# Attention output of two blocks transposed and copied together, in the bank of the transposed probabilities

## The edit

The third group's blocks go in the order of remainders 0, 1, 4, 5, 8, 9, 12, 13, 2, 3, and so on. Two blocks of adjacent remainders are transposed in one step of four transposes, into the unused columns of `bPT`, and copied by one instruction of 512 elements that writes two adjacent elements at a time. The step comes at every second block, later in the iteration. `attm` has a third buffer, over a part of `smask`. Semaphore counts of `b_attn` are halved.

```diff
-    for _r in sorted(range(_dil), key=lambda r: (r % 4, r) if _dil == 16 else r):
+    for _r in sorted(range(_dil), key=lambda r: (r % 4 // 2, r // 4, r % 2) if _dil == 16 else (r, 0, 0)):
...
-        attm = [at(f"attm{i}", 59.375 + 0.5 * i, 256) for i in range(2)]
+        attm = [at(f"attm{i}", kb, 256) for i, kb in enumerate((59.375, 59.875, 52.5))]
...
-        bO65, bAT = bOB[:, 0:260], bfv(bOB)[:, 768:1024]
+        bO65 = bOB[:, 0:260]
+        bAT = bfv(bPT).rearrange("p (h two i) -> p h two i", h=4, two=2)[:, :, 0, :]
...  pt
+                if ix >= G2 + 4:
+                    e.wait_ge(sg["b_attn"], q * 8 + (ix - G2 - 4) // 2 + 1)
...  pv
-                if ix >= G2 + 2:
-                    e.wait_ge(sg["b_attn"], q * 16 + ix - G2 - 1)
...  attn_tr
-                k = q * 16 + ix - G2
-                e.wait_ge(sg["b_attm"], k + 1)
-                e.wait_ge(sg["b_fold"], q * 32 + min(ix + 2, NBLK) - G1)
+                k = (q * 16 + ix - G2) // 2
+                e.wait_ge(sg["b_attm"], 2 * k + 2)
+                e.wait_ge(sg["b_ptcopy"], N0 + min(ix + 3, NBLK))
                 if ix > G2:
                     e.wait_ge(sg["b_attn"], k)
-                for j in range(2):
-                    ins = e.transpose(bAT[:, j * 128:(j + 1) * 128], attm[ix % 2][:, j * 128:(j + 1) * 128], identb[:])
+                for par in range(2):
+                    for j in range(2):
+                        ins = e.transpose(bAT[:, 2 * par + j, :], attm[(ix + par) % 3][:, j * 128:(j + 1) * 128], identb[:])
...  the loop of TensorE
                 scores(ix)
                 if ix + 1 < NBLK:
                     transp(ix + 1)
-                if ix - 3 >= G2:
-                    attn_tr(ix - 3)
...
                 pe_c(e, q, 2 * ix)
+                if ix - 4 >= G2 and ix % 2 == 0:
+                    attn_tr(ix - 4)
                 if ix >= 1:
                     pt(ix - 1)
...
-            attn_tr(NBLK - 3)
+            attn_tr(NBLK - 4)
             pt(NBLK - 1)
             pe_c(e, q, T_TAIL)
             pv(NBLK - 1)
             pe_c(e, q, T_TAIL + 1)
             attn_tr(NBLK - 2)
-            attn_tr(NBLK - 1)
...  attn_copy of ScalarE
-                e.wait_ge(sg["b_attr"], q * 16 + ix - G2 + 1)
-                e.activation(out=AT3.rearrange("p j (i d) -> p j d i", d=16)[:, :, r_, :],
-                             in_=bAT.rearrange("p (j i) -> p j i", j=2), func=AF.Copy).then_inc(sg["b_attn"], 1)
+                e.wait_ge(sg["b_attr"], q * 8 + (ix - G2) // 2 + 1)
+                e.wait_ge(sg["b_ptcopy"], N0 + min(ix + 4, NBLK))
+                e.activation(out=AT3.rearrange("p j (i d) -> p j i d", d=16)[:, :, :, r_:r_ + 2],
+                             in_=bAT.rearrange("p (d j) i -> p j i d", d=2), func=AF.Copy).then_inc(sg["b_attn"], 1)
...  the loop of ScalarE
                 if 2 * ix in YT_AT[q]:
                     act_c(e, q, 2 * ix)
-                if ix - 3 >= G2:
-                    attn_copy(ix - 3)
...
                     evac(ix + 3)
...
+                if ix - 4 >= G2 and ix % 2 == 0:
+                    attn_copy(ix - 4)
                 act_c(e, q, 2 * ix + 1)
-            attn_copy(NBLK - 3)
+            attn_copy(NBLK - 4)
             act_c(e, q, T_TAIL)
             act_c(e, q, T_TAIL + 1)
             attn_copy(NBLK - 2)
-            attn_copy(NBLK - 1)
...  divide
-                if ix >= G2 + 2:
-                    e.wait_ge(sg["b_attr"], k - 1)
-                e.tensor_tensor(out=heads(attm[ix % 2][:]), in0=O3[:, :, 0:64], in1=den[:].unsqueeze(2).to_broadcast([128, 4, 64]),
+                if ix >= G2 + 3:
+                    e.wait_ge(sg["b_attr"], q * 8 + (ix - G2 - 3) // 2 + 1)
+                e.tensor_tensor(out=heads(attm[ix % 3][:]), in0=O3[:, :, 0:64], in1=den[:].unsqueeze(2).to_broadcast([128, 4, 64]),
```

More of the change, by code:

```diff
@@ L1298, in pool_d @@
                     load_dp(e, dp)
-            e.wait_ge(sg["b_attn"], 16 * (q + 1))
+            e.wait_ge(sg["b_attn"], 8 * (q + 1))
             e.dma_start(out=wos[:], in_=wout).then_inc(sg["wos_in"], 16)
@@ L1502, in sp_gains @@
         def sp_gains(e):
-            e.wait_ge(sg["b_attn"], 32)
+            e.wait_ge(sg["b_attn"], 16)
             e.dma_start(out=gain1[:], in_=gains[1:2, :].partition_broadcast(128)).then_inc(sg["gains_in"], 16)
```

## The computation

```python
for gi, (window, dilation) in enumerate(((128, 1), (512, 4), (2048, 16))):
    o_g, lse_g = dilated_group_attention(q[:, :, sl], k[:, :, sl], v[:, :, sl], window, dilation)
alpha = softmax(stack(lses), axis=0)
attn = sum(alpha[..., None] * outs, axis=0).reshape(B, S, 256)
ssm_out = s5_branch(u, ...)
merged = gate0 * (attn @ w_attn_out) + gate1 * ssm_out
x = x + merged @ w_out
x = x + (silu(h2 @ w_ffn_gate) * (h2 @ w_ffn_up)) @ w_ffn_down   # h2 = rmsnorm(x)
return rmsnorm(x, norm_final_g)
```

## Baseline

| | |
|---|---|
| measured, median of 3 | 2169.56 us (2169.13 to 2397.72) |
| profiled execution | 2161.52 us, span 2160.0 us |
| TensorE busy | 1973.8 us (91%) |
| VectorE busy | 956.1 us (44%) |
| ScalarE busy | 904.1 us (42%) |
| `attn_copy`, first to last start | 338.5 to 974.4 us |
| 875 to 900 us: PE, DVE, ACT busy of 25 us | 22.04, 20.37, 19.64 |
| 925 to 950 us | 20.28, 15.63, 21.14 |
| 950 to 975 us | 9.72, 11.36, 13.17 |

### One profiled run, no edit

One profiled execution on the slowest core, in us unless ns is written; L12 is line 12 of the kernel. 1 busy time (PEld: TensorE's weight loads), 2 busy tenths in 40 slices (PEclk: granted clock), 3 DMA queues, 4 the chain that ended last, 5 costly groups with the idle time before them and its releaser, 6 DMA issues.

```text
span 2160.0 us, 37358 instructions; the slowest of 8 cores (2146.1 to 2160.0 us)
## 1 busy us (share of the span) xinstructions
PE 1973.8 (91%) x11880; PEld 1040.1 (48%) x11880; DVE 956.1 (44%) x1986; ACT 904.1 (42%) x1752; POOL 354.5 (16%) x644
## 2 busy tenths in 40 slices
PE   4888658799999999869999998999999999999998
PEld 2555446544444667644444444444444444444443
DVE  5984647645554547854454322232323222222322
ACT  4666537725444655773243232232424242323311
POOL 1555635400001235640000200000000000000000
PEclk9999879899999999989999999999999999999999
DMA  6526457662333333675234792111111202020201
GB/s 182 144 72 146 119 144 209 159 125 89 117 127 100 98 88 110 163 159 117 79 117 111 147 196 78 46 69 49 59 59 39 78 20 98 20 98 16 82 1 59
DMA packets 81132, 215.50 MB, mean 100 GB/s; under 512 B 15408, under 2 KB 37168, under 8 KB 76720
## 3 DMA queue, kind: packets, MB, share of 16 engines
q1 hardware_dynamic: 73600, 166.45, 23.6%
q0 software_dynamic: 7344, 46.66, 12.9%
HBM read 205.48 MB, written 57.39 MB: 122 GB/s over the span
## 4 chain that ended last, share of the span: by engine, by line
PE 76%; DVE 6%; issue 5%; DMA 4%; ACT 4%; SPq 2%; POOL 1%; DVEq 0%; another core or an unknown queue 0%; ACTq 0%; POOLq 0%
PE bank L1666 14%; PE bank L1645 14%; PE bank L1650 14%; PE bank L1349 5%; PE bank L1354 5%; PE bank L1398 4%; PE bank L810 4%; PE bank L1375 2%; PE bank L1370 2%; PE bank L613 2%; PE bank L816 2%; PE bank L1365 1%; PE bank L859 1%; SPq L475 1%; DMA tab<-ssm_tab 1%
## 5 line engine op out<-in xcount | busy, mean ns | idle before, releaser
L1645 PE MATMUL bank<-h2fm,wgu 128*128 128x512 bf16 x1408 | 332.6, 379 | 1.2 <-DVE xres L1454 1.2
L1650 PE MATMUL bank<-h2fm,wgu 128*128 128x512 bf16 x1408 | 332.6, 379 | 0.0
L1623 DVE TENSOR_TENSOR actb<-silu,bank 128x512 bf16<-128x512 f32 x176 | 121.1, 688 | 426.0 <-PE bank L1650 412.3
L1666 PE MATMUL bank<-wd,actb 128*128 128x512 bf16 x1408 | 309.6, 380 | 0.0
L1585 ACT ACTIVATE silu<-bank 128x512 f32<-128x512 f32 x176 | 105.2, 598 | 407.1 <-PE bank L1645 405.7
L1645 PEld LDWEIGHTS bank<-h2fm,wgu 128*128 128x128 bf16 x1408 | 137.7, 98 | 167.5 <-issue 1.6
L1650 PEld LDWEIGHTS bank<-h2fm,wgu 128*128 128x128 bf16 x1408 | 137.8, 98 | 166.1
L1666 PEld LDWEIGHTS bank<-wd,actb 128*128 128x128 bf16 x1408 | 136.9, 98 | 160.2 <-issue 1.3
L810 PE MATMUL bank<-wg,h_fm 128*128 128x512 bf16 x768 | 193.1, 397 | 4.4 <-DMA wg<-wqkv 3.1
L960 ACT ACTIVATE prob<-bank,ob 128x256 bf16<-128x256 f32 (+1 forms) x384 | 136.9, 430 | 118.8 <-DVE ob L1053 93.7
L1510 ACT ACTIVATE junkf<-xr 128x1024 bf16<-128x1024 f32 x32 | 33.8, 1058 | 226.6 <-DVE xr L1603 226.6
(11 more groups left out here) (194 smaller groups left out, 2845.5 us busy)
## 6 DMA issues: line engine op xcount, KB each, us to landing
xst<-x SPq DMA_DIRECT2D x32, 512.0 KB, 6.7
xres<-x SPq DMA_DIRECT2D x32, 512.0 KB, 5.1
x1buf<-xres SPq DMA_DIRECT2D x32, 512.0 KB, 3.6
xf<-x1buf SPq DMA_DIRECT2D x32, 512.0 KB, 4.3
xr<-x1buf SPq DMA_DIRECT2D x32, 512.0 KB, 3.3
out<-xr SPq DMA_DIRECT2D x32, 512.0 KB, 2.6
maty<-ssm_mats SPq DMA_DIRECT2D x16, 896.0 KB, 6.3
dpw<-wdp POOLq DMA_DIRECT2D x8, 1664.0 KB, 14.9
```

The lines of the kernel that those rows point to most:

```text
L1623: e.tensor_tensor(out=AC3[:, c, :], in0=silu[m % 2][:], in1=banks[2 + m % 2][:, :], op=ALU.mult).then_inc(sg["f_act"], 1)
L1645: ins = e.matmul(banks[m % 2][:, :], lhsT=W[:, kc, cs], rhs=H2[:, kc, :], start=kc == 0, stop=kc == 7)
L1650: ins = e.matmul(banks[2 + m % 2][:, :], lhsT=W[:, 8 + kc, cs], rhs=H2[:, kc, :], start=kc == 0, stop=kc == 7)
L1666: ins = e.matmul(bF[k % 3][:, :], lhsT=AC3[:, c, i * 128:(i + 1) * 128], rhs=WDF[c][:, half * 512:(half + 1) * 512], start=c == 0, stop=c ...
```

## Measured

Run time stayed within half a per cent, down by 0.36%.

The changed kernel took 2160.07 us (median of 9; 2155.0 to 2390.0), the kernel before 2169.13 us (median of 9; 2162.66 to 2416.53). The ratio is 0.9964, 95% interval 0.9949 to 0.9978: 7.8 us faster, between 4.8 and 11.1 us (ratio times 2169.13). The highest times are of executions in which one die ran at a lower clock, which the comparison leaves out; the others spread over 6.3 us (2155.0 to 2161.34) and 6.9 us (2162.66 to 2169.56). That is nearly as much as the gain, so the place of the gain is read from the trace, over all eight cores.

A forecast was written before the change was run, and what follows sets the result against it. In the last sixteen attention blocks of each sequence no engine is full: TensorE waits for others and the blocks end in a serial tail. 2169.6 - 7 (loop) - 8 (tails) = about 2154 us, range 2140 to 2168.

The forecast's parts named there:

- The two waits vanish: TensorE, last sixteen attention blocks: waits for ScalarE's output copy (18.6 us) and VectorE's fold (15.6 us) should nearly vanish.
- In the loop ... I keep about a fifth, 7 us: Loop of the last sixteen blocks: of 34.2 us of waits removed, about a fifth, 7 us, was credited as gain.
- About 4 us less in this tail, and as much in the other: Serial end of each sequence: one copy for two blocks, the product free of it, saves about 4 us each, 8 us.
- The load ahead of the tail stays: Second sequence's end: the 16.96 us load before the three serial copies stays, only moving earlier with the loop.
- likeliest guess of 1.3 us: ScalarE's attention-output copy: 512 elements, written as two neighbours, take 0.6 to 2.5 us, likeliest about 1.3.
- The rival: Doubled copy takes 2.5 us; next probabilities wait 1.5 us in 14 pairs, 21 us, ending near 2175; no separate chance given.

## Afterwards

### Why the direction was right and the gain half of the forecast

The forecast was 2154 us, 15 us faster, within 2%; the measured gain is 7.8 us (4.8 to 11.1), on the same side, and the time, 2160.07 us, is inside the range of 2140 to 2168. The range says little, since four of the nine times of the kernel before lie in it too; the gain is the better test, and it is half of the forecast.

The outcome has one main cause on either side. The gain comes first from the shorter copy of the attention output, 16 copies of 637 ns in place of 32 of 1258: a short copy alone, put into the kernel before with bank, pairs and order untouched (379 ns each, tokens in block order), took 4.8 us off the third groups of both sequences, that is their last sixteen attention blocks up to the first gate matmul (201.1 to 196.3 us, mean over the cores), and 3.9 us off the kernel (0.2 to 7.8). The other bank, the pairs and the later place are worth about as much again, but TensorE's clock took most of that back: the whole change took 5.9 us off the third groups (to 195.2 us), and 9.7 us (to 191.4) when matmuls whose result nobody reads kept its clock up. That the rest has a worth of its own shows with the copy made long again in the changed kernel (2346 ns for a pair). The third groups took 201.1 us then and the kernel 1.0012 of the time before, but there too the clock fell; on the one core where it stayed up in blocks 36 to 44 they took 196.5 us. No run takes bank, pairs and place apart.

- **The two waits vanish: right.** The product of probabilities and values waited 18.6 us for the copy, the transposes 15.6 us for the fold; 3.8 and 1.3 us are left of them. But they were no measure of the gain: some 27 us came back as longer waits for the copies of q and k, of the probabilities and of the state-space branch.
- **"In the loop ... I keep about a fifth, 7 us": this term failed.** From block 32 to the last weight the loop gave 0.3 us, from two opposite parts. The last blocks, 42 to 47, gave 3.7 us: there the copy had stood between ScalarE's softmax and its next evictions (blocks 45 to 46 of the second sequence went from 4.39 to 3.62 us, to 3.70 with the short copy alone, and to 3.58 with a long copy in the new place). But blocks 32 to 42 took 3.3 us more. Their pace comes from VectorE: its copy of the transposed q and k starts 7.38 us behind block 36's weight before (906.26 less 898.88 on core 5) and 7.30 us after (all cores: 7.3 to 7.4 and 7.1 to 7.3), so a TensorE that waits less before it only waits longer at it. Its waits became one pause of 2.33 us, and behind it the clock was granted at 0.50: eight matmuls took 1.90 us in place of 1.07. In blocks 36 to 44 the clock fell once over all eight cores before and 26 times after. With 20 idle matmuls in two such pauses of each sequence the clock stayed at 1.00 and the third groups took 191.4 us, 3.8 less. The Trainium skill (TensorE: Matmul & The Clock Gate, section "HAM oscillation — how this bites in real kernels") tells of a kernel whose waits for DMA between groups of matmuls lower the clock, so that each group begins slow; these traces agree, with 1.90 against 1.07 us, behind a wait for VectorE.
- **"About 4 us less in this tail, and as much in the other": right in kind, too large.** From the last weight to the first gate matmul it is 8.1 and 8.2 us before and 5.3 and 5.4 after, 5.5 us for both instead of 8. The three copies left the chain, but the other steps of the last two blocks (transposes, product, fold, division) stay in series. Either cure does most of it: with a long copy in the new bank the end took 5.5 and 5.6 us, with a short copy in the old bank 6.3 and 6.4.
- **The load ahead of the tail stays: right, and it took some of the gain.** Blocks 46 to 47 of the second sequence went from 5.39 to 6.79 us. The load of the running output takes as long as before (15.1 us before and 15.2 after, mean over the cores), but the blocks between its issue and block 46's weight take 10.7 us in place of 12.1, so the last block waits longer for it. It is issued some 2 us behind the weights' loads for the next stage (940.7 and 938.7 us on core 5); whether it is long for that is not shown, since no run changed it.
- **The copy: likeliest guess of 1.3 us was twice too long.** 512 elements in neighbouring pairs took 637 ns. The Trainium skill (SBUF — State Buffer, section "Door 1: The DMA port swizzle") says that SBUF works in lines of 16 bytes and wants at least two accesses to each for full bandwidth; these copies agree, though no run varied the distance: single elements 32 bytes apart cost 4.25 ns each (2346 less 1258 ns, over 256), pairs no more than runs of 128 (637 less 379 ns, over 256: 1.0 ns).
- **The rival, a copy of 2.5 us for a pair that holds up the next probabilities: it would have cost the gain and no more.** Made that long (2346 ns), the copy cost 5.9 us, a part of it by falls of the clock, and brought the time to that of before, not to 2175 us: the next probabilities waited 10.5 us for it instead of 21.

### What to carry to other kernels

Waits that an engine no longer has are worth what the engine behind the next wait can give: look for the instruction that sets the pace (here VectorE's copy, 7.4 and 7.3 us behind block 36's weight before and after) before crediting them. A removed wait can join two short pauses of TensorE into one longer one, behind which its clock may fall: look at the granted clock there, on every core, and move work into the pause. Do the same with the experiments: a run meant to price the copy alone was made slower by falls of the clock of its own. Where a copy scatters 2-byte elements, order the work so that neighbours are written together.

### What was not expected of the hardware

- A pair of neighbouring 2-byte elements is as cheap for ScalarE as a long run: 512 in 637 ns, against 2346 ns for 512 single ones 32 bytes apart.
- The lower clock came behind a single pause of 2.33 us, after which the clock was granted at 0.50; before, pauses of 1.18 and 0.35 us in the same iteration left the clock at 1.00. Nor does the pause alone decide: the clock fell at 26 of 32 such places, and in the kernel with the long copy waits of 3.28 and 3.27 us at the same place left it at 0.50 on one core and at 1.00 on another (16 matmuls in 1.87 and 1.05 us). 20 matmuls (1.28 us) that compute nothing of use made two blocks 1.1 us shorter (13.7 to 12.6).
